# Hybrid decoder layer on 8 cores: first loads ahead of the masks, FFN weights in two transfers, table copies and Toeplitz blocks later

**Profile.** One profiled execution on the slowest core, in us unless ns is written; L12 is line 12 of the kernel. 1 busy time (PEld: TensorE's weight loads), 2 busy tenths in 40 slices (PEclk: granted clock), 3 DMA queues, 4 the chain that ended last, 5 costly groups with the idle time before them and its releaser, 6 DMA issues.

```text
span 1535.2 us, 19872 instructions; the slowest of 8 cores (1528.7 to 1535.2 us)
## 1 busy us (share of the span) xinstructions
PE 1427.9 (93%) x6996; PEld 663.0 (43%) x7136; DVE 716.6 (47%) x1180; ACT 422.8 (28%) x608; POOL 127.2 (8%) x168
## 2 busy tenths in 40 slices
PE   3998999999997999999979999999999889999993
PEld 1444444444443444444434444444444344444441
DVE  0688444378367311135651222436845741113476
ACT  2112323431324311123331111233232341111332
POOL 1000000000002000011210000000000110001111
PEclk9999999999899999999989999999989999999997
DMA  9696850334733398470459992012383309664111
GB/s 149 95 143 129 144 138 1 75 50 69 113 79 55 70 150 133 73 96 28 93 102 169 196 182 55 1 56 49 62 138 83 55 28 166 117 115 54 43 42 55
DMA packets 45040, 140.27 MB, mean 91 GB/s; under 512 B 19216, under 2 KB 27408, under 8 KB 34192
## 3 DMA queue, kind: packets, MB, share of 16 engines
q0 software_dynamic: 25376, 106.96, 43.3%
q1 hardware_dynamic: 19568, 32.03, 6.7%
HBM read 235.45 MB, written 10.49 MB: 160 GB/s over the span
## 4 chain that ended last, share of the span: by engine, by line
PE 81%; DVE 10%; issue 3%; DMA 3%; ACT 2%; POOL 1%; DVEq 0%; ACTq 0%; POOLq 0%
PE psall L537 36%; PE psall L550 17%; PE psall L597 4%; PE psall L679 4%; DVE arena L968 2%; PE psall L649 2%; DVE arena L991 2%; PE psall L704 2%; DMA arena<-ffn_w_in 2%; PE psall L647 2%; PE psall L684 2%; PE psall L633 2%; PE psall L585 2%; PE psall L692 2%; PE psall L715 2%
## 5 line engine op out<-in xcount | busy, mean ns | idle before, releaser
L537 PE MATMUL psall<-arena 128*128 128x512 bf16 x2758 | 612.8, 381 | 37.9 <-DMA arena<-ffn_w_in 26.7
L537 PEld LDWEIGHTS psall<-arena 128*128 128x128 bf16 x2816 | 275.8, 98 | 369.3 <-issue 44.1
L1172 DVE TENSOR_TENSOR arena<-arena,psall 128x512 bf16<-128x512 f32 x176 | 121.0, 688 | 417.7 <-ACT arena L819 401.4
L550 PE MATMUL psall<-arena 128*128 128x512 bf16 x1378 | 305.2, 379 | 2.0 <-ACT arena L897 0.4
L819 ACT ACTIVATE arena<-psall 128x512 f32<-128x512 f32 x176 | 105.0, 597 | 475.5 <-PE psall L537 433.0
L550 PEld LDWEIGHTS psall<-arena 128*128 128x128 bf16 x1408 | 137.0, 98 | 163.2 <-issue 1.3
L773 ACT ACTIVATE arena<-arena 128x1024 bf16<-128x1024 f32 (+1 forms) x64 | 67.6, 1057 | 232.2 <-DVE arena L968 225.5
L968 DVE SCALAR_TENSOR_TENSOR arena<-arena,psall 128x1024 f32<-128x1024 f32 x48 | 58.6, 1220 | 126.6 <-PE psall L550 116.1
L945 DVE TENSOR_TENSOR arena<-arena 128x16 f32<-128x16 f32 (+8 forms) x188 | 98.7, 525 | 20.7 <-ACT arena L814 2.8
L434 POOL TENSOR_TENSOR arena<-arena 128x1 f32<-128x1 f32 x64 | 69.4, 1085 | 407.2 <-DVE arena L982 407.2
L1003 DVE SCALAR_TENSOR_TENSOR arena<-arena 128x1024 f32<-128x1024 f32 x64 | 82.0, 1284 | 25.8 <-POOL arena L434 24.4
(11 more groups left out here) (121 smaller groups left out, 975.3 us busy)
## 6 DMA issues: line engine op xcount, KB each, us to landing
arena<-ffn_w_in POOLq DMA_DIRECT2D x44, 1024.0 KB, 13.1
arena<-ffn_w_out POOLq DMA_DIRECT2D x8, 1536.0 KB, 20.4
arena<-ffn_w_out POOLq DMA_DIRECT2D x8, 1280.0 KB, 19.2
arena<-x SPq DMA_DIRECT2D x16, 512.0 KB, 18.7
arena<-mix_w_g_ssm POOLq DMA_DIRECT2D x8, 1024.0 KB, 10.2
out<-arena SPq DMA_DIRECT2D x16, 512.0 KB, 2.7
arena<-mix_w_g_conv POOLq DMA_DIRECT2D x8, 768.0 KB, 7.5
arena<-x_t POOLq DMA_DIRECT2D x4, 1024.0 KB, 12.9
```

What stands on the lines that cost most here:

```text
L537: ins = pe.matmul(bank(key, h), lhsT=w[:, k, c0:c0 + 128], rhs=XT[:, k, th * 512:(th + 1) * 512], start=k == 0, stop=k == 7)
L550: ins = pe.matmul(bank(key, h), lhsT=H[:, k, s * 128:(s + 1) * 128], rhs=WOUT[:, k, h * 512:(h + 1) * 512], start=k == 0, stop=k == NF - 1)
L1172: free(dve.tensor_tensor(H[:, f, th * 512:(th + 1) * 512], TMPA[u % 2], bank(key, 1), ALU.mult), key)
```

**Old kernel.**

| | us |
|---|---|
| median of 3 runs | 1534.44 (1532.04 to 1537.09) |
| the profiled execution | 1536.32 |
| its span, slowest core (6) | 1535.2 |
| spans of the 8 cores | 1528.7 to 1535.2 |
| TensorE busy | 1427.9 (93%) |
| VectorE busy | 716.6 (47%) |
| ScalarE busy | 422.8 (28%) |
| POOL busy | 127.2 (8%) |

**Reference program.**

```
def swiglu(x, w_in, w_out):                      # w_in (1024, 5632), w_out (2816, 1024)
    gate, up = jnp.split(x @ w_in, 2, axis=-1)
    return (jax.nn.silu(gate) * up) @ w_out

x = layer_norm(ALPHA*x + 0.5*swiglu(x, ffn1_w_in, ffn1_w_out), ln1_g, ln1_b)
mix = token_mixer(x, ...)        # gated short convolution beside an S5 diagonal state space
x = layer_norm(ALPHA*x + mix, ln2_g, ln2_b)
x = layer_norm(ALPHA*x + 0.5*swiglu(x, ffn2_w_in, ffn2_w_out), ln3_g, ln3_b)
e = (p @ ple_w_in) * sigmoid(x @ ple_w_gate)
x = layer_norm(ALPHA*x + e, ln4_g, ln4_b)
```

**Change tried.** The first loads are issued ahead of POOL's masks, and in another order: x_t half 0, weights 0, weights 1, x_t half 1, weights 2. The weights of an FFN's column pair come in two transfers of 512 KB, one for each column tile, with a semaphore for each half; the host lays the columns out accordingly, and TensorE waits for the second half only in units with odd f. TensorE no longer waits for the masks at its start but before the first table transposes. The two last steps of the prologue stand behind units 30 and 31 instead of both behind 30. ScalarE's casts stand behind the silus of units 33, 34 and 35, and the Toeplitz blocks behind units 36, 38, 40 and 42.

```diff
-TP_AFTER = (35, 37, 39, 41)
+CAST_AFTER = (33, 34, 35)
+TP_AFTER = (36, 38, 40, 42)
...
+FWN = {k: [j for j in WKEYS if WSLOT[j] == WSLOT[k] and j[0] == "f"].index(k) for k in WKEYS if k[0] == "f"}
...
+    s_wb = [sem("second_weights%d" % i) for i in range(4)]
...
     def pool_program(pool):
+        def load_f(m, st, j):
+
+            key = ("f", m, st, j)
+            i, n = WSLOT[key], WN[key]
+            if n > 0:
+                full(pool, last_use_of_weights([k for k in WKEYS if WSLOT[k] == i][n - 1]))
+            for h, s_half in enumerate((s_ws, s_wb)):
+                pool.dma_start(out=WS[i][:, 2048 * h:2048 * h + 2048],
+                               in_=wi_d[st][j][:, 2048 * h:2048 * h + 2048]).then_inc(s_half[i], 16)
...
+        load_xt(0, 0)
+        load_f(0, 0, 0)
+        load_f(0, 0, 1)
+        load_xt(0, 1)
+        load_f(0, 0, 2)
         pool.wait_ge(s_const, 1)
         pool.affine_select(out=IDF, in_=IDF, pattern=[[-1, 128]], compare_op=ALU.is_equal, fill=0.0,
                            base=0, channel_multiplier=1).then_inc(s_idf, 1)
...
-        load_xt(0, 0)
-        load(("f", 0, 0, 0), wi_d[0][0])
-        load_xt(0, 1)
-        for j in (1, 2):
-            load(("f", 0, 0, j), wi_d[0][j])
...
-                        load(("f", m, st, j + ahead), wi_d[st][j + ahead])
+                        load_f(m, st, j + ahead)
...
         def ffn_unit(m, st, f, th):
             key = ("f", m, st, f, th)
-            w = WS8[weights(("f", m, st, f // 2))]
+            wkey = ("f", m, st, f // 2)
+            w = WS[weights(wkey)][:, 2048 * (f % 2):2048 * (f % 2) + 2048].rearrange("p (k c) -> p k c", k=8)
+            if f % 2 == 1:
+                pe.wait_ge(s_wb[WSLOT[wkey]], 16 * (FWN[wkey] + 1))
...
         def tables_pt(q):
             if q == 0:
                 pe.wait_ge(s_ptdv, 1)
+                pe.wait_ge(s_idf, 2)
+                pe.wait_ge(s_const, 2)
...
-        pe.wait_ge(s_idf, 2)
-        pe.wait_ge(s_const, 2)
         for key in psum_order():
...
             act.activation(out=TMPA[u % 2], in_=bank(key, 0), func=AF.Silu).then_inc(s_silu, 1)
+            if m == 0 and st == 0 and u in CAST_AFTER:
+                tables_cast(CAST_AFTER.index(u))
...
                 tables_pt(key[1])
-                if key[1] < 3:
-                    tables_cast(key[1])
...
                 next(steps, None)
-                if u == PT_AFTER[0] - 1:
+                if u == PT_AFTER[0]:
                     assert next(steps, "end") == "end"
```

More of the change, by code:

```diff
@@ L436, in pool_program @@
         load_xt(0, 0)
-        load(("f", 0, 0, 0), wi_d[0][0])
+        load_f(0, 0, 0)
+        load_f(0, 0, 1)
         load_xt(0, 1)
-        for j in (1, 2):
-            load(("f", 0, 0, j), wi_d[0][j])
+        load_f(0, 0, 2)
+        pool.wait_ge(s_const, 1)
+        pool.affine_select(out=IDF, in_=IDF, pattern=[[-1, 128]], compare_op=ALU.is_equal, fill=0.0,
+                           base=0, channel_multiplier=1).then_inc(s_idf, 1)
+        mk = MASK4.rearrange("p (a b c) -> p a b c", a=4, b=8)
+        pool.affine_select(out=mk, in_=mk, pattern=[[0, 4], [16, 8], [0, 16]], compare_op=ALU.is_ge,
+                           fill=0.0, base=15, channel_multiplier=-1).then_inc(s_idf, 1)
         for m in range(2):
@@ L473, in pool_program @@
                     for j in range(3):
-                        load(("f", m, 1, j), wi_d[1][j])
+                        load_f(m, 1, j)
                     for s in range(8):
@@ L479, in pool_program @@
             if m == 0:
-                load(("f", 1, 0, 0), wi_d[0][0])
+                load_f(1, 0, 0)
             for _, ln, s in [k for k in LN_SEQ if k[0] == m and k[1] >= 2]:
@@ L489, in pool_program @@
                     full(pool, ("o", 0, 1, 7))
-                    load(("f", 1, 0, 1), wi_d[0][1])
+                    load_f(1, 0, 1)
                 if m == 0 and ln == 3 and s == 3:
@@ L496, in pool_program @@
                     load_xt(1, 1)
-                    load(("f", 1, 0, 2), wi_d[0][2])
-                    load(("f", 1, 0, 3), wi_d[0][3])
+                    load_f(1, 0, 2)
+                    load_f(1, 0, 3)
                 rstd(m, ln, s)
@@ L534, in ffn_unit @@
             for h in range(2):
-                c0 = 256 * h + f % 2 * 128
                 for k in range(8):
-                    ins = pe.matmul(bank(key, h), lhsT=w[:, k, c0:c0 + 128], rhs=XT[:, k, th * 512:(th + 1) * 512],
+                    ins = pe.matmul(bank(key, h), lhsT=w[:, k, 128 * h:128 * h + 128], rhs=XT[:, k, th * 512:(th + 1) * 512],
                                     start=k == 0, stop=k == 7)
@@ L1364 @@
     for i in (1, 2):
-        wi = rows(f["ffn%d_w_in" % i]).reshape(128, 8, 2, NJ, 256)
-        shared["ffn%d_w_in" % i] = flat(wi.transpose(3, 0, 1, 2, 4), 2)
+        wi = rows(f["ffn%d_w_in" % i]).reshape(128, 8, 2, NJ, 2, 128)
+        shared["ffn%d_w_in" % i] = flat(wi.transpose(3, 0, 4, 1, 2, 5), 2)
         shared["ffn%d_w_out" % i] = np.ascontiguousarray(rows(f["ffn%d_w_out" % i]))
```

**Estimate beforehand.** TensorE, busy 1427.9 of 1535.2 us, was taken as the bound, paced by VectorE from about 84 us. Gains 4.3 + 3.9 + 2.06 + 1.7 = 12.0, less 1.0, took the 1534.4 us median to 1523.4, range 1518 to 1531.

**Effect.** Change in run time: -0.7%.

| | before | after |
|---|---|---|
| median | 1533.8 (4 runs) | 1523.42 (3 runs, 1523.40 to 1524.15) |
| the profiled execution | 1536.32 | 1523.42 |
| its span, slowest core | 1535.2 (core 6) | 1522.2 (core 0) |
| median of the 8 cores' spans | 1530.0 | 1518.4 |

The ratio is 0.993, with a 95% interval of 0.9917 to 0.9943, so the change makes the kernel 0.7% faster. The forecast was 1523.4 us, range 1518 to 1531. A fourth run of the changed kernel took 1604.7 us in a state that slows a whole die, and comparisons leave such runs out.

What follows compares the result with a forecast made beforehand.

Steps and rivals of the forecast that it cites:

- Start: TensorE's first matmul moves from 22.7 to 18.4 us through earlier issue and half transfers: 4.3 us gained, ends 2.65 and 5.3.
- No second wait: Before unit 2, TensorE's 4.06 us wait for weights 1 goes, with slow matmuls behind it worth 1.6 us.
- x_t half 1 a tie: Unit 4 wants x_t half 1 at 34.3 us, just when it lands; up to 1 us either way.
- Nothing in the chain to the sines shortens: VectorE's first long step follows ScalarE's sines, which hang on unit 0, so it moves by the start's 4.3 us.
- VectorE's waits: Up to unit 17, VectorE's 7 waits for ScalarE shrink to handoffs: 3.9 us gained, units 17 and 30 8.2 us sooner.
- Last step: One prologue step moves behind unit 31: unit 33's wait shrinks by 2.06 us, and 1.7 us of slow clock behind it goes.
- New wait for the cast: Before the first Toeplitz block TensorE waits about 1.0 us for ScalarE's last cast, ends 0 and 1.5.
- x tiles, added waits, POOL's issues: Later x tiles hidden by 4 us, 88 added TensorE waits taken as 0 (0 to 0.9 us), POOL's extra issues hidden.
- rival of late x tiles: First x tile lands 9.5 us after its output block, holding TensorE 7 us: 1532 us, no change; chance 0.07.
- 11.0 us at the output block: Total gain: 12.0 us behind unit 33 less the new 1.0 us wait, with everything later moved as a whole.
- x_t 1 late: Unit 4 waits 3 us for x_t half 1, slow behind it: 1528 us; chance 0.18, shared with several slow stretches.
- slower half transfers: Halves slower everywhere make weights late in every period with w_out: 32 us lost against 11 gained, 1555 us; chance 0.05.

Runs made afterwards that it cites:

- e7_tp37: Changed kernel with the first Toeplitz block behind unit 37 instead of 36; ratio 0.9929 to the kernel before.
- e11_quarters: Changed kernel with x_t half 0 and the first column tile of weights 0 each loaded in two parts over k; median 1522.24 us, ratio 0.9922.
- e12_both: Changed kernel with first loads in parts over k and the first Toeplitz block behind unit 37; 1523.1 us, ratio 0.9924.
- e9_step30: Changed kernel with both last prologue steps behind unit 30 again; first output block 4.2 us later, ratio 0.9958 to the kernel before.
- e10_casts: Changed kernel with ScalarE's three casts behind the copies of the table transposes again; ratio 0.9946 to the kernel before.
- e6_split_first: Changed kernel with half transfers for the first three column pairs only, whole ones elsewhere; ratio 0.9933 to the kernel before.
- e4_whole: Changed kernel with whole 1 MB weight transfers in all FFNs; start 3.6 us later, ratio 0.9966 to the kernel before.
- e2_order: Kernel before with only weights 1 loaded ahead of x_t half 1; output block 3.9 us sooner, ratio 0.9993.

**Why the prediction came true, step by step.**

- **Start, 4.3 us (2.65 to 5.3).** 4.8 in the median of cores. The parts were 1.0 to 1.3 for the early issue (1.3 taken) and 3.6 for halving, which is above the upper end of 3.2 that I drew from half a transfer: this term was sized too small. The 5.3 us between the landings of x_t half 0 and weights 0 came from core 6, where it was shortest; on the other cores of that profile it was 5.7 to 7.5. In the changed kernel one half landed 2.9 us behind x_t on core 0, and the second one 3.4 us behind that, 6.35 in all.
- **No second wait, x_t half 1 a tie.** Right. It landed at 34.1 on core 0 without a wait; core 3 waited 0.6 us, and in e7_tp37 seven of eight cores waited, up to 1.2 us. It was covered, as e11_quarters shows with 1.9 us on its slowest core; e12_both shows where the cover ends.
- **Nothing in the chain to the sines shortens, so it moves by 4.3.** It moved by 4.5 in the median of the cores (37.2 to 32.75), where the start moved by 4.8. Between the two profiled cores (37.17 to 33.55) it is only 3.6 for a start 4.2 sooner, as more of unit 0 ran slow on the later one. I had taken the slow beginning as a constant; it is not, in either kernel: ScalarE's first silu comes 6.4 to 7.9 us behind the start on the cores of before and 6.3 to 7.5 on those of after. There the spacing of the matmuls, 0.43 instead of 0.22 us, tells slow from fast; the clock column of 18 to 23 us says 1.00.
- **VectorE's waits, 3.9 us, and 8.2 at unit 30.** Right to 0.4 us: 3.5 in the median of the cores, 3.9 between the two profiled ones, and 8.0 at unit 30, with a wait of 1.13 us of TensorE near unit 21 (1 was said).
- **Last step, 2.06 + 1.7.** Right: 10.0 us ahead at unit 31, and e9_step30 gives it alone as 4.2 with a somewhat longer slow stretch.
- **New wait for the cast, 1.0.** 1.1. What I had not seen is that the move of the casts itself gains nothing (e10_casts).
- **x tiles, added waits, POOL's issues: 0.** Right in what they cost, to within 3 us for the last two by e6_split_first. The 4 us of cover for the x tiles were not there: the first tile took 5.9 to 9.3 us to land instead of 4.9, and on three cores VectorE waited for it. The rival of late x tiles came near; none of it reached TensorE, as the next wait took it up.
- **11.0 us at the output block.** 10.5 in the median. "Everything later is moved as a whole" holds to about 1 us here: the median core ends 11.6 us sooner in the profiled execution, and 10.1 sooner than that of before if all three runs of the changed kernel are taken (1519.9 against 1530.0). It does not hold as a rule: see the section above. The medians of the runs differ by 10.4 us, and the runs of before spread over 5 us, so that the forecast of 1523.4 was met to less than 0.1 us is luck; the mechanism stands on the landmarks. The lower end of the gain is also added up wrongly: its terms give 4.5 us and not 5.5, which would have put the upper end of the range at 1532.
- **Rivals.** x_t 1 late and slower half transfers did not come, and x tiles were late by too little to matter. The rule of the Trainium skill (DMA: Bandwidth & Descriptors, Anatomy of one DMA: about 2 us fixed per transfer; the advice on batches of 1 MiB stands in its section Bandwidth) does not add up for queued transfers: four halves took 6.7 us per MB, a whole MB 5.2 to 6.8, and x_t half 1 behind two added transfers was not 4 us late but as early as in e4_whole (33.4 against 34.0). In e4_whole nothing was faster for being whole.

**What to carry to other kernels.**

In this kernel the transfer that the first instruction waits for was worth cutting to what that instruction needs (3.6 us); the same cut elsewhere bought and cost nothing that could be measured, and a second cut brought the start 4.8 us forward but the work only 1.8, as the next part then was waited for. Before adding up the waits that an edit removes on the busiest engine, ask which engine paces the stage: in e2_order TensorE would have got back 5.7 us and VectorE's chain passed on 3.4 to 3.9. And when an edit is worth a few microseconds, read it at a landmark close behind it on every core; the end of the kernel mixes it with slow stretches that come or stay away in steps of about 1.7 us.

**What the runs showed that I had not expected.**

- The same wait of 2.5 us was followed by a granted clock of 1.00 on one core and by slow matmuls on another of the same execution, and the rest of the kernel, 1331.4 to 1339.1 us, goes with how much of this a core has (correlation 0.88). The Trainium skill (TensorE: Matmul & The Clock Gate, What's actually happening) says that the clock follows how busy TensorE has been recently, and that the moment of the change varies from run to run with the phase. The trace agrees in that equal waits end either way, 1.00 on core 0 and 0.91 on core 4 over the same 20 us; that the phase decides it no run here shows.
- An earlier start by 4.8 us (e11_quarters) was worth 1.8: the eight matmuls of the first part took 3.57 us, and then unit 0 waited 0.8 to 2.7 us for the rest of its data.
- 1.6 us of earlier issue brought the data only 1.0 to 1.3 us sooner.
